# Six pieces of the adaLN modulation moved from the own-rows stage into the first three heads

### What does this kernel compute?

```python
cond = jax.nn.silu(c)
mod = cond @ w_ada[l] + b_ada[l]
sh_a, sc_a, gt_a, sh_m, sc_m, gt_m = [m[:, None, :] for m in jnp.split(mod, 6, axis=-1)]
h = rmsnorm(x, norm_mix_g[l]) * (1.0 + sc_a) + sh_a
x = x + gt_a * hybrid_mixer(h, cos, sin, w_in[l], ...)        # MLA and mLSTM, 8 heads each
h = rmsnorm(x, norm_ffn_g[l]) * (1.0 + sc_m) + sh_m
x = x + gt_m * hier_moe(h, w_group[l], ...)                   # 32 experts of 512
```

### Which lines change?

Pieces 18 to 23 leave the own-rows stage. Each is now loaded as two halves of 1 MB, one in the upper half of hmT and one in the upper half of oaT (heads 4 to 7, not written yet); so only one piece is in the buffers at a time. The load of piece 18 is issued at the end of the own-rows stage, 19 and 20 in head 0, 21 and 22 in head 1, 23 in head 2. The matmuls of a piece follow one of the projections of the head; its columns follow a later one. In heads 0 to 3 one cast is issued ahead of the others. CASTS changes so that heads 0 and 1 issue one cast less and heads 4 and 5 one more. The gate's row (8 KB, to device memory) is written in the fifth head instead of at the end of the own-rows stage.

```diff
-        wada_e = [whole(hmT), whole(oaT)]
+        wada_e = [flat(x[:, 4:8, :]).rearrange("p (k n) -> p k n", n=512) for x in (hmT, oaT)]
...
         def end_pool(g, n):
-            if n < HALVES + 2:
-                g.wait_ge(*W("pe_mc", "w", 7))
-            else:
-                g.wait_ge(*W("pe_adl", "mm", n - 2))
-            g.dma_start(out=wada_e[n % 2].rearrange("p (a k) n -> p a (k n)", a=4), in_=w_ada[n].rearrange("p (a n) -> p a n", a=4)).then_inc(*J("wade%d" % (n % 2), n))
+            g.wait_ge(*(W("pe_mc", "w", 7) if n == HALVES else W("pe_adl", "mm", n - 1)))
+            for h in range(2):
+                g.dma_start(out=wada_e[h].rearrange("p (a k) n -> p a (k n)", a=2),
+                            in_=w_ada[n][:, h * 4096:(h + 1) * 4096].rearrange("p (a n) -> p a n", a=2)).then_inc(*J("wade%d" % h, n))
...
         def own_pool(g):
-            end_pool(g, 18)
-            end_pool(g, 19)
             after(g, ("v_mc", "st", 7, 7), ("a_mc", "sb", 7), ("pe_mc", "u", 7, 7), ("a_no", "xs", 7), ("pe_no", "tr", 7, 1))
             g.dma_start(out=flat(wcq), in_=w_cq).then_inc(*J("wcq", "all"))
             after(g, ("pe_adl", "mm", 17))
             for i in range(3):
                 head_w_pool(g, 0, i)
-            end_pool(g, 20)
             head_pack_pool(g, 0)
-            end_pool(g, 21)
             head_w_pool(g, 0, 3)
-            end_pool(g, 22)
-            end_pool(g, 23)
+            end_pool(g, HALVES)
 
         def own_pe(pe):
             after(pe, ("v_no", "hT", 7, 1))
             gate_mm_pe(pe, "go", hT)
-            later_pe(pe, 18)
-            for tg in range(2):
-                kv_pe(pe, "ko", kv_o, hT, tg)
-                later_pe(pe, 19 + tg)
+            later_col_pe(pe, 17)
+            kv_pe(pe, "ko", kv_o, hT, 0, 1)
             gate_tr_pe(pe, "go", tab_o, True)
             pe.wait_ge(*W("wcq", "all"))
             for tg in range(2):
...
-                later_pe(pe, 21 + tg)
-            later_pe(pe, 23)
-            later_col_pe(pe, 23)
...
         OWN_DONE = (("a_go", "emt"), ("v_go", "gates"), ("pe_go", "uT"), ("v_ko", "pss", 1), ("pe_ko", "pss", 1), ("v_cq", "cqn", 1, 3),
-                    ("pe_cq", "ss", 1), ("tab", "emt"), ("v_adl", "col", 23))
+                    ("pe_cq", "ss", 1), ("tab", "emt"), ("v_adl", "col", 17))
...
-        CASTS = [4, 4, 3, 3, 3, 3, 3, 2]
+        CASTS = [3, 3, 3, 3, 4, 4, 3, 2]
...
                     if hh:
                         head_pack_pool(g, hh + 1)
-                    experts_bf16_pool(g, first, CASTS[hh])
-                if hh + 1 < H:
+                    experts_bf16_pool(g, first, 1)
+                    if hh < 3:
+                        end_pool(g, HALVES + 2 * hh + 1)
+                        experts_bf16_pool(g, first + 1, 1)
+                    else:
+                        experts_bf16_pool(g, first + 1, CASTS[hh] - 1)
                     g.wait_ge(*W("v_mo", "convk", hh))
                     g.wait_ge(*W("v_mo", "convq", hh))
                     halo_pool(g, hh + 1)
                     head_w_pool(g, hh + 1, 3)
+                    if hh < 2:
+                        end_pool(g, HALVES + 2 * hh + 2)
+                    if hh < 3:
+                        experts_bf16_pool(g, first + 2, CASTS[hh] - 2)
...
+        def piece_step(k, hh, tg):
+
+            if k == "o" and hh < 3:
+                return ("mm", "col")[tg], HALVES + 2 * hh
+            if k in "vq" and 1 <= hh <= 3 and tg == 0:
+                return ("mm" if k == "v" else "col"), HALVES + 2 * hh - 1
+            return None, None
...
+                step, n = piece_step(k, hh, tg)
+                if step == "mm":
+                    later_mm_pe(pe, n, bank_of(pe, m_banks if k == "o" else t_banks))
+                elif step == "col":
+                    later_col_pe(pe, n, bank_of(pe, m_banks if k == "o" else t_banks))
                 yield
```

More of the change, by code:

```diff
@@ L266, in later_dve, with later_mm_pe @@
             later_row_dve(v, n)
-        def later_mm_pe(pe, n):
-            b = take(pe)
+        def later_mm_pe(pe, n, b=None):
+            b = take(pe) if b is None else b
             for kc in range(KC):
@@ L280, in later_mm_pe @@
                 else:
-                    w = wada_e[n % 2][:, kc, :]
-                    if kc == 0:
-                        pe.wait_ge(*W("wade%d" % (n % 2), n))
+                    w = wada_e[h][:, k, :]
+                    if k == 0:
+                        pe.wait_ge(*W("wade%d" % h, n))
                 q = 32 * (kc % 4)
@@ L290, in later_mm_pe, with later_col_pe @@
             pe_bank["adl", n] = b
-        def later_col_pe(pe, n):
-            b = take(pe)
+        def later_col_pe(pe, n, b=None):
+            b = take(pe) if b is None else b
             pe.wait_ge(*W("v_adl", "row", n))
             for j in range(4):
-                i = pe.matmul(bank(b)[:, j:j + 1], row4[n % 2][:, j * 128:(j + 1) * 128], four)
+                i = pe.matmul(bank(b)[:, j:j + 1], row4[n % 2 if n < HALVES else 1][:, j * 128:(j + 1) * 128], four)
             i.then_inc(*I("pe_adl", "col", n))
@@ L303, in later_row_dve @@
             if n >= 2:
-                v.wait_ge(*W("pe_adl", "col", n - 2))
-            v.tensor_copy(row4[n % 2], bank(pe_bank["adl", n])).then_inc(*I("v_adl", "row", n))
+                v.wait_ge(*W("pe_adl", "col", n - 2 if n < HALVES else n - 1))
+            v.tensor_copy(row4[n % 2 if n < HALVES else 1], bank(pe_bank["adl", n])).then_inc(*I("v_adl", "row", n))
         def later_col_dve(v, n):
@@ L1011, in own_sp @@
                 sp.dma_start(out=tab_d[n], in_=tab_o["Bn" if k == "emt" else k]).then_inc(*J("tab", k))
-            gate_row_sp(sp, 1, 23)
         def own_pool(g):
-            end_pool(g, 18)
-            end_pool(g, 19)
             after(g, ("v_mc", "st", 7, 7), ("a_mc", "sb", 7), ("pe_mc", "u", 7, 7), ("a_no", "xs", 7), ("pe_no", "tr", 7, 1))
@@ L1077, in own_dve @@
             gate_dve(v, "go", tab_o, True)
[L1078 to L1081, removed]
+            later_col_dve(v, 17)
+            kv_dve(v, "ko", kv_o, T, 0, 1)
             gate_tr_dve(v, "go", tab_o, True)
@@ L1087, in own_dve @@
                                            cqr, ALU.mult, ALU.mult).then_inc(*I("v_cq", "cqn", tg, c))
-                later_dve(v, 21 + tg)
-            later_dve(v, 23)
-            later_col_dve(v, 23)
         START_TURNS = "ppppp t ppppp t ppppp t ppppp tt ppppp tt ppppp t"
@@ L1146, in heads_sp @@
                     sp.dma_start(out=hp_o[k], in_=tab_d[n, hh:hh + 1, :].to_broadcast([128, T])).then_inc(*J("bc_" + k, hh))
-        CASTS = [4, 4, 3, 3, 3, 3, 3, 2]
+                if hh == 4:
+                    gate_row_sp(sp, 1, 23)
+        CASTS = [3, 3, 3, 3, 4, 4, 3, 2]
         def halo_pool(g, hh):
@@ L1294, in project_dve @@
                     yield from conv_dve(v, "v_mo", hp_o["kpre"], 8 + hh, hp_o["acc"], "convk", hh)
-                    yield
                 else:
-                    for _ in range(5):
+                    for _ in range(4):
                         yield
+                step, n = piece_step(k, hh, tg)
+                if step == "mm":
+                    later_row_dve(v, n)
+                elif step == "col":
+                    later_col_dve(v, n)
+                yield
             while True:
```

### What did one profiled run look like?

One profiled execution on the slowest core, in us unless ns is written; L12 is line 12 of the kernel. 1 busy time (PEld: TensorE's weight loads), 2 busy tenths in 40 slices (PEclk: granted clock), 3 DMA queues, 4 the chain that ended last, 5 costly groups with the idle time before them and its releaser, 6 DMA issues.

```text
span 2978.9 us, 42007 instructions; the slowest of 8 cores (2951.7 to 2978.9 us)
## 1 busy us (share of the span) xinstructions
PE 2327.6 (78%) x14868; PEld 1381.3 (46%) x15032; DVE 1095.5 (37%) x1960; ACT 1043.1 (35%) x1819; POOL 452.5 (15%) x528
## 2 busy tenths in 40 slices
PE   1378877866877787599899957968888889786985
PEld 1234433333333333244344426656566667574664
DVE  3536651454665555511111662212222223121211
ACT  4125431565666666411010313322332333221321
POOL 1000000000000000000000012314242324132311
PEclk9589987988898898699999978989999999898778
DMA  9989997899998886779985768998999898999996
GB/s 224 169 154 182 181 140 127 115 125 122 126 128 117 115 119 92 101 116 143 153 124 107 211 196 199 189 227 189 216 208 220 195 232 182 179 157 174 168 172 110
DMA packets 87161, 476.99 MB, mean 160 GB/s; under 512 B 40408, under 2 KB 40664, under 8 KB 58992
## 3 DMA queue, kind: packets, MB, share of 16 engines
q0 software_dynamic: 73920, 429.05, 84.4%
q1 hardware_dynamic: 13040, 45.26, 5.5%
HBM read 880.89 MB, written 161.60 MB: 350 GB/s over the span
## 4 chain that ended last, share of the span: by engine, by line
DMA 43%; PE 33%; ACT 8%; issue 7%; DVE 7%; another core or an unknown queue 1%; POOL 1%; DVEq 0%; ACTq 0%; POOLq 0%; SPq 0%
DMA D_out<-big 30%; PE ps L467 12%; DMA big<-D_w_ada 5%; PE ps L1249 4%; PE ps L2227 4%; DMA big<-D_w_pab 3%; PE ps L1834 2%; DMA big<-D_w_head 2%; DMA big<-D_x_ctx 1%; PE ps L2241 1%; PE ps L1530 1%; PE ps L1527 1%; DVE big L773 1%; DMA big<-D_x_own 1%; ACT big L2258 1%
## 5 line engine op out<-in xcount | busy, mean ns | idle before, releaser
L2227 PE MATMUL ps<-big 128*128 128x256 bf16 x4992 | 600.9, 285 | 112.5 <-DVE big L2287 56.6
L467 PE MATMUL ps<-big 128*128 128x512 bf16 (+2 forms) x2677 | 600.8, 382 | 48.8 <-DMA big<-D_w_pab 18.8
L2227 PEld LDWEIGHTS ps<-big 128*128 128x128 bf16 x4992 | 506.5, 102 | 211.0 <-issue 130.0
L2258 ACT ACTIVATE big<-ps,big 128x256 bf16<-128x256 bf16 x624 | 288.4, 600 | 439.8 <-PE ps L2207 439.8
L467 PEld LDWEIGHTS ps<-big 128*128 128x128 bf16 (+1 forms) x2752 | 263.9, 101 | 365.1 <-issue 88.9
L2287 DVE SCALAR_TENSOR_TENSOR big<-ps,big 128x512 f32<-128x512 f32 x312 | 220.0, 747 | 354.8 <-DMA D_out<-big 281.5
L1249 PE MATMUL ps<-big 128*128 128x512 bf16 x1011 | 272.3, 405 | 29.2 <-DMA big<-D_w_head 27.2
L2241 PE MATMUL ps<-big 128*128 128x512 bf16 x1209 | 282.0, 390 | 10.5 <-ACT big L2258 5.1
L2280 DVE TENSOR_TENSOR big<-ps,big 128x512 bf16<-128x512 f32 x78 | 53.9, 692 | 542.6 <-PE ps L2227 431.7
L2161 POOL DMA_INDIRECT D_out<-big x78 | 125.1, 1604 | 683.4 <-DVE big L2287 531.6
L2241 PEld LDWEIGHTS ps<-big 128*128 128x128 bf16 x1248 | 122.8, 101 | 159.4 <-issue 46.8
(11 more groups left out here) (316 smaller groups left out, 2401.8 us busy)
## 6 DMA issues: line engine op xcount, KB each, us to landing
big<-D_w_down_e POOLq DMA_DIRECT2D x22, 2048.0 KB
big<-D_w_gate_e POOLq DMA_DIRECT2D x21, 2048.0 KB
big<-D_w_up_e POOLq DMA_DIRECT2D x21, 2048.0 KB
big<-D_w_ada POOLq DMA_DIRECT2D x14, 2048.0 KB, 28.3
D_bf_up<-D_w_up_e POOLq DMA_DIRECT2D x11, 2048.0 KB, 51.2
D_bf_gate<-D_w_gate_e POOLq DMA_DIRECT2D x11, 2048.0 KB, 68.6
big<-D_bf_up POOLq DMA_DIRECT2D x11, 2048.0 KB
big<-D_bf_gate POOLq DMA_DIRECT2D x11, 2048.0 KB
```

The lines of the kernel that those rows point to most:

```text
L467: i = pe.matmul(bank(b)[0:m, 0:n], w[:, kc, m0:m0 + m], rhs[:, kc, t0:t0 + n], start=(kc == 0), stop=(kc == nk - 1))
L2227: i = pe.matmul(bank(b)[:, h * CAP:(h + 1) * CAP], w[:, kc, fc * 128:(fc + 1) * 128], xgT[s % 2][:, kc, :], start=(kc == 0), stop=(kc == K ...
L2258: i = a.activation(xgT[s % 2][:, kc, :], pb[:, c * CAP:(c + 1) * CAP], AF.Identity, bias=sh_m[:, kc:kc + 1], scale=gsc_m[:, kc:kc + 1])
```

### How long did it take before?

| | |
|---|---|
| time before, median of 3 runs | 2989.24 us (2989.17 to 2997.59) |
| the profiled execution | 2980.51 us, span of its slowest core 2978.9 us |
| spans of the eight cores | 2951.7 to 2978.9 us |
| granted TensorE clock, mean of the span | 0.888 on the slowest core |
| own-rows stage, slowest core | about 395 to 514 us |
| own heads, slowest core | about 514 to 1263 us |
| DMA busy share, 600 to 800 us | 0.99 and 1.00 |
| a matmul of a piece (L285), median | 390 ns, 16 of them in four row groups at once |

### Did it help?

New time over old: 1.0154, so slower.

The changed kernel took 3042.13 us (median; 3038.75 us its fastest) against 2993.41 us before (four runs of each): a ratio of 1.0154, with a 95% interval of 1.0106 to 1.0201. It is slower by 1.5%, where 0.4% faster had been forecast. In some executions the cores of a die show a lower granted clock and the time is longer, as in one of the four here (3123.13 us) and in two of the four of the last experiment; ratios, and that experiment's times, leave them out, medians do not. The profiled execution took 3045.43 us, its slowest core 3043.6 us.

The account below looks back on a forecast made before the run. Piece loads and the pieces' own work were taken to hold the own-rows stage, full DMA engines the first heads. Terms -45 + 29 + 5 = -11 us gave 2978 us, range 2955 to 3002.

Parts of the forecast that it names:

- The six pieces leave the own-rows stage: Own-rows stage: 22.7 us of TensorE idling and 22 us of the pieces' work go, 45 us shorter.
- Five pieces in and two casts out: Heads 0 to 2, DMA engines full: pieces at 12.6 us, casts at 16.8 us, 63 - 34 = 29 us more.
- The two casts moved to the fifth and sixth head: Heads 4 and 5: 34 us of casts against a free tenth of 94 us per head; about 5 us shows.
- The sum: Whole kernel: -45 + 29 + 5 = -11 us, with the stages behind the heads shifted without a change.
- the list of what the heads pay: Heads: 29 us more in heads 0 to 2, about 5 us for a cast more each in heads 4 and 5.
- The strongest way to a slower kernel: Heads: TensorE waits for pieces, 5 us more each, and weights slip: +25 us, about 3003 us; slower by over 0.3% 0.23.

Follow-up runs that it names:

- the last experiment: The kernel before with the row's write in the fifth head and the changed kernel's casts, no piece moved: 3062.31 and 3070.86 us against 3007.62 us before.

### Why was the prediction wrong?

The main cause, shown: the changed kernel writes the gate's row, 2,048 elements of 4 bytes, in the fifth head and ahead of the sixth head's tables on one queue, at a time when the DMA engines are full of casts. The row took 199.5 us to land instead of 16.9, and every engine stood still for about 73 us. With the row written behind the last tables and nothing else altered the kernel took 2970.1 us instead of 3042.13, which is 0.995 of the time before, and no engine waited for a table. With the same 8 KB at the same place as 128 runs of 64 bytes it took 2973.47 us, and the row landed in 16.0 us.

The forecast had three terms and a sum. The places below are marks at the same place in both programs, means over the eight cores.

- The six pieces leave the own-rows stage, which gets 45 us shorter (22.7 us of waits, 22 us of the pieces' matmuls and columns). Right in kind, too large: the heads began 31.0 us earlier. The pieces' work had been priced at the slow-clock duration of 1.90 + 1.81 us each; four of the six sets of matmuls took 1.05 us, and all the pieces' matmuls and columns together 15.9 us. And waits that the pieces had covered came out, 5.7 us on ScalarE, 4.0 and 1.6 us on VectorE.
- Five pieces in and two casts out cost the first three heads 29 us, as the DMA engines were at a share of 1.00 there. Wrong: when the fourth head's convolutions were done the changed kernel was as far ahead (33.3 us) as at the start of the heads (31.0 us). With the row and the casts moved as in the change but no piece moved the same heads became 23 us shorter, so, if the two add, five pieces cost about 20 us, 4 us each, and a cast about 11; 12.6 and 16.8 had been taken. A DMA share of 1.00 said that something was always in flight, but a moved transfer cost only what it held back: TensorE waited 27.2 us for weights in the first heads before, 22.7 us for pieces in the changed kernel.
- The two casts moved to the fifth and sixth head mostly fit into the tenth of the time that a DMA share of 0.90 left free, and 5 us of them show. Wrong in size: with the row behind the tables the lead shrank from 30.6 to 4.1 us between the convolutions of the fifth and the seventh head, as TensorE waited 44.8 us for weights in a stretch where it had waited for none. The free tenth was a mean over the head; the weights are asked for behind the casts, and wait for them: in the changed kernel the last cast of the fifth head landed at 991.0 us, and the weights issued behind it at 994.5 us, 79.0 us after their issue.
- The sum, 11 us less. With the row behind the tables the kernel was 14.1 us shorter (mean span), near to it by luck, as every term was off: -31.5 us in the own-rows stage where -45 had been forecast, -1.6 up to the fourth head's convolutions instead of +29, +29.0 from there to the seventh head's instead of +5, and -10.0 behind them, 8.5 of it behind the heads, instead of nothing. Where the last comes from wasn't followed.
- The step that failed outright was the list of what the heads pay, five pieces more, two casts less and two casts moved: the row's write was in the change and had no term, being 8 KB in an account that went by bytes. In the changed kernel it made VectorE wait 72.8 us for a table, and the stages behind the heads shifted by that loss without a change (59.4 us late at the end of the heads, 59.9 us in the span). Before, the row held nothing up: it ran where the DMA share was 0.34, and landed in 16.9 us. The strongest way to a slower kernel had been named as TensorE waiting for pieces in the middle of a head, at a price of 25 us and 3003 us in all. Those waits did come, 22.7 us in all, but in place of the 27.2 us for weights; what made the kernel slower was another wait, on another queue.

What decides whether the row does harm was shown in part. The row moved alone into the kernel before, with pieces and casts as they were, cost nothing (ratio 1.0002), as it landed in 89.3 us, most of its elements in 10 us in which no cast was in flight and the weights ran short. The row with the new casts and no moved piece cost it all (82.1 us of waiting; 3062.31 and 3070.86 us, against 3007.62 us before on that chip). With one cast taken from the fifth head of the changed kernel and four left in the sixth the row still took 184.4 us. Whether three casts in the sixth head would be few enough wasn't tried, nor the new casts without row and pieces.

### What carries over to other kernels?

Price a moved transfer by its elements and by what stands behind it on its queue, not by its bytes: here 2,048 elements of 4 bytes were 2,048 packets for 8 KB, while a cast of 2 MB was 64 packets. Write a scattered row where the other queues are idle, or behind everything that a later stage waits for, or make its runs longer. A mean DMA share, 0.90 or 1.00, told here neither that there was room nor that there was none; look at what stands in the queue ahead of the next thing that is waited for.

### What did the runs show of the hardware?

- A queue of 4-byte elements and a queue of casts from f32 to bf16 inside device memory shared the DMA engines about packet for packet: 28 to 51 elements in 10 us beside 28 to 36 packets of 32 KB that take 4.75 us each; 257 to 345 in 10 us beside 202 to 306 packets of 4 KB; 1,622 in 10 us when the others ran short. The landing time of one row of 8 KB lay between 16.9 us (before) and 200.4 us (row and casts moved, no piece).
- With 128 runs of 64 bytes it was 16.0 us in the full stretch, twelve times less than with 4-byte elements. The Trainium skill (DMA: Bandwidth & Descriptors, "Rules for kernel authors") says that a non-contiguous last dimension becomes one descriptor for each element, and to make it contiguous; the trace agrees: with the 4-byte form there were 2,130 packets of 4 bytes on that queue from 890 to 1095 us, semaphore writes among them.
- An issue of the synchronization engine can itself be held: one table's issue took 74.9 us with the row's elements in front, against 0.32 us for the median of the 24.
- A cost can lie in the meeting of two changes: moving the row alone gave 1.0002 of the time before, the row with the new casts about 1.02.
